# Reordering the attention steps of a hybrid attention and convolution trunk: a score between the two keys

### What is the reference?

```python
def mla_mixer(u, w_in, q_norm_g, kv_norm_g, w_q_up, w_kv_up, qn_g, kn_g, w_out, cos, sin):
    z = u @ w_in
    c_q, c_kv, k_rope, gate = jnp.split(z, [Q_LORA, Q_LORA + KV_LORA, Q_LORA + KV_LORA + QK_ROPE], axis=-1)
    q = (rmsnorm(c_q, q_norm_g) @ w_q_up).reshape(bsz, s_len, N_HEADS, QK_HEAD)
    kv = (rmsnorm(c_kv, kv_norm_g) @ w_kv_up).reshape(bsz, s_len, N_HEADS, QK_NOPE + V_HEAD)
    k_nope, v = kv[..., :QK_NOPE], kv[..., QK_NOPE:]
    k = jnp.concatenate([k_nope, broadcast(k_rope)], axis=-1)
    q = apply_rope_tail(rmsnorm(q, qn_g), cos, sin)
    k = apply_rope_tail(rmsnorm(k, kn_g), cos, sin)
    o = causal_block_attention(q, k, v).reshape(bsz, s_len, ATT_WIDTH)
    return (jax.nn.silu(gate) * o) @ w_out
```

### What does the change do?

In each attention step the order was key 2p, probabilities, key 2p+1, score, score. It becomes key 2p, probabilities, score, key 2p+1, score, on TensorE, ScalarE and VectorE alike; on ScalarE the first score's exponential now comes ahead of the second score's root spread. Key tiles go from four to three. The key sums are written into the bank of the pair's first key instead of the second's, so key 2p+2 waits for var_k where key 2p+3 did, and the first four sums no longer wait for the second key. Four sums, not six, stand between the score's products. Early on, the four products of the token totals (stat_done) move behind the first slot of cq, which now waits for one copy only; the rotation of the keys' rotary part moves from ahead of a weight split into the gate stage, in two parts; the query rotation is done in four quarters instead of two halves, and starts earlier.

```diff
-K_RING = 4
+K_RING = 3
-        K_BANK, SUMS_BANK, S_BANK, U_BANK, IDLE_BANK, E_BANK = 4, 5, 6, 4, 4, 4
+        K_BANK, FILL_BANK, SUMS_BANK, S_BANK, U_BANK, IDLE_BANK, E_BANK = 4, 5, 4, 6, 4, 4, 4
...
-            pe.wait_ge(x_summed, KT)
-
-            pe.wait_ge(c_taken_a, 1)
-            for t in range(TT):
-                mm = pe.matmul(banks[:, 1, STAT_COL + t:STAT_COL + t + 1], total[:, t * P:(t + 1) * P], ones[:, 0:1],
-                               start=True, stop=True)
-            mm.then_inc(stat_done, 1)
-
...
-            pe.wait_ge(c_taken_a, 2)
-            pe.wait_ge(c_taken_v, 2)
+            pe.wait_ge(c_taken_a, 1)
             for q in range(SPC):
                 dense_slot("cq", 0, q, DENSE["cq"], (xo_hi, xo_lo), TOK)
+                if q == 0:
+                    pe.wait_ge(x_summed, KT)
+                    for t in range(TT):
+                        mm = pe.matmul(banks[:, 1, STAT_COL + t:STAT_COL + t + 1], total[:, t * P:(t + 1) * P],
+                                       ones[:, 0:1], start=True, stop=True)
+                    mm.then_inc(stat_done, 1)
...
-                if h >= 2 and h % 2:
+                if h >= 2 and h % 2 == 0:
 
                     pe.wait_ge(var_ready, K_ROOT + h // 2)
...
                 if m == 0:
-                    pe.wait_ge(k_squared, 2 * p + 2)
-
-                    pe.wait_ge(k_split, 2 * p + 2)
+                    pe.wait_ge(k_split, 2 * p + 1)
+                if m % TT == 0:
+                    pe.wait_ge(k_squared, 2 * p + m // TT + 1)
...
-                    if between:
+                    if between and m < TT:
                         key_sum(p, m)
                 if between:
-                    for m in range(len(products), 2 * TT):
+                    for m in range(TT, 2 * TT):
                         key_sum(p, m)
...
-                if p < PAIRS:
-                    keys(2 * p + 1)
-                if p == 0:
-                    turn_queries(1, 1)
                 if p == STEPS - 1:
                     first_out(0)
...
                     score(2 * (p - SCORE_LAG), p)
+                if p < PAIRS:
+                    keys(2 * p + 1)
+                if p == 0:
+                    turn_queries(1, 1)
+                if 0 <= p - SCORE_LAG < PAIRS:
                     score(2 * (p - SCORE_LAG) + 1, p)
...
-                    spread_root(h)
+                    exponent(h)
                     spread_root(h + 1)
-                    exponent(h)
                     exponent(h + 1)
...
+                    if j == 0 and q == 1:
+                        sines_of_keys()
+                    if j == 0 and q == 3:
+                        cosines_of_keys()
...
-                if i == PAIRS // 2 + 1:
-                    rotate_queries(0)
+                if i == PAIRS // 2 - 1:
+                    rotate_queries(0, 0)
+                if i == PAIRS // 2:
+                    rotate_queries(0, 1)
+                if i == PAIRS - 1:
+                    rotate_queries(1, 0)
             rest_of_queries(0, QUERY_TURNS_AFTER[PAIRS - 1])
-            rotate_queries(1)
+            rotate_queries(1, 1)
```

More of the change, by code:

```diff
@@ L268, in build @@
              ("gap", 1792), ("y_nat", [P, CHUNK], F32),
-             ("kT_hi", [P, K_RING, T], F32R), ("kT_lo", [P, K_RING, T], F32R),
+             ("gap", 4096), ("kT_hi", [P, K_RING, T], F32R), ("kT_lo", [P, K_RING, T], F32R),
              ("q_one", [P, HEADS, TOK], F32R)],
@@ L331, in build @@
         banks = ctx.enter_context(nc.psum_tensor("banks", [P, 8, 512], F32))
-        K_BANK, SUMS_BANK, S_BANK, U_BANK, IDLE_BANK, E_BANK = 4, 5, 6, 4, 4, 4
+        K_BANK, FILL_BANK, SUMS_BANK, S_BANK, U_BANK, IDLE_BANK, E_BANK = 4, 5, 4, 6, 4, 4, 4
         STAT_COL = 300
+        SUMS_COL = 0
         def sems(*names):
@@ L402, in dense_bank @@
         def dense_bank(d):
-            return SUMS_BANK if d == DENSE["aout"] else d % 2
+            return FILL_BANK if d == DENSE["aout"] else d % 2
         def tile4(bank, width):
@@ L656, in turn_queries @@
                 if part:
-                    pe.wait_ge(q_roped, half + 1)
+                    pe.wait_ge(q_roped, 2 * half + 2)
                 for g in range(half * GROUPS // 2, (half + 1) * GROUPS // 2):
@@ L701, in key_sum @@
                 if m == 0:
-                    pe.wait_ge(k_squared, 2 * p + 2)
-                    pe.wait_ge(k_split, 2 * p + 2)
+                    pe.wait_ge(k_split, 2 * p + 1)
+                if m % TT == 0:
+                    pe.wait_ge(k_squared, 2 * p + m // TT + 1)
                 i, t = divmod(m, TT)
-                mm = pe.matmul(banks[:, SUMS_BANK, m:m + 1], squares[:, i, t * P:(t + 1) * P], ones[:, 0:1],
+                at = SUMS_COL + m
+                mm = pe.matmul(banks[:, SUMS_BANK, at:at + 1], squares[:, i, t * P:(t + 1) * P], ones[:, 0:1],
                                start=True, stop=True)
@@ L1133, in _ @@
                     round_probs(2 * (p - TURN_LAG) + 1)
[L1134 to L1137, removed]
                 if p == STEPS - 1:
@@ L1144, in _ @@
                 if 0 <= p - SCORE_LAG < PAIRS:
+                    spread_root(2 * (p - SCORE_LAG))
+                if p < PAIRS:
+                    round_keys(2 * p + 1)
+                if p == 0:
+                    round_queries(1, 1)
+                if 0 <= p - SCORE_LAG < PAIRS:
                     h = 2 * (p - SCORE_LAG)
-                    spread_root(h)
+                    exponent(h)
                     spread_root(h + 1)
-                    exponent(h)
                     exponent(h + 1)
@@ L1384, in _, with sines_of_keys, cosines_of_keys @@
             prefetch(slot_of("cq", 0, 2) + RING - 1)
-            step(dve.tensor_tensor(kr_tmp[:], kr_raw, r_x[:].unsqueeze(2).to_broadcast([P, TT, ROPE]), ALU.mult))
             once = kr_rot[:, :, 0, :]
[L1388 to L1392, removed]
+            def sines_of_keys():
+                step(dve.tensor_tensor(kr_tmp[:], kr_raw, r_x[:].unsqueeze(2).to_broadcast([P, TT, ROPE]), ALU.mult))
+                dve.tensor_tensor(once[:, :, 0:HALF], kr_tmp[:, :, HALF:], k_sin[:, :, 0:HALF], ALU.mult)
+                step(dve.tensor_tensor(once[:, :, HALF:], kr_tmp[:, :, 0:HALF], k_sin[:, :, HALF:], ALU.mult))
+            def cosines_of_keys():
+                step(dve.tensor_tensor(kr_tmp[:], kr_tmp[:], k_cos[:], ALU.mult))
+                step(dve.tensor_tensor(once, once, kr_tmp[:], ALU.add))
+                dve.tensor_copy(kr_rot[:, :, 1, :], once).then_inc(kr_ready, 1)
             for q in range(SPC):
@@ L1425, in _, with rotate_queries @@
                         dve.tensor_scalar(cq_nat[own], cq_nat[own], r_cq[own, 0:1], None, ALU.mult).then_inc(cq_normed, 1)
[L1427 to L1431, removed]
+            def rotate_queries(half, piece):
+                n = HEADS // 4
+                hs = slice(half * 2 * n + piece * n, half * 2 * n + (piece + 1) * n)
+                dve.wait_ge(dense_taken, DENSE["q"] + half * PAIRS // 2 + (piece + 1) * PAIRS // 4)
                 part, once = q_raw[own, hs, NOPE:], q_rot[own, hs, 0, :]
@@ L1522, in _ @@
                     prefetch(FIRST["kv_last"])
[L1523 to L1526, removed]
                 if p in Y_AT:
@@ L1532, in _ @@
                     scale_scores(2 * (p - SCORE_LAG))
+                if p < PAIRS:
+                    rest_of_keys(2 * p + 1)
+                if p == 0:
+                    rest_of_queries(1, 1)
+                if 0 <= p - SCORE_LAG < PAIRS:
                     scale_scores(2 * (p - SCORE_LAG) + 1)
@@ L1536, in _ @@
                     dve.wait_ge(sums_done, p + 1)
-                    dve.scalar_tensor_tensor(var_k[:], banks[:, SUMS_BANK, 0:2 * TT].rearrange("p (h t) -> p h t", h=2), 1.0 / QKH,
+                    dve.scalar_tensor_tensor(var_k[:], banks[:, SUMS_BANK, SUMS_COL:SUMS_COL + 2 * TT].rearrange("p (h t) -> p h t", h=2), 1.0 / QKH,
                                              ss_kr[:].unsqueeze(1).to_broadcast([P, 2, TT]), ALU.mult, ALU.add).then_inc(
```

### Where does the old version spend its time?

The page is one execution under the profiler, slowest core; times in us unless marked ns, Lnnn a source line. Parts: engine busy times, 40 slices in busy tenths (PEclk is TensorE's granted clock), DMA queues, the critical chain, the costliest instruction groups (busy, mean ns, idle before and its releaser), DMA issues.

```text
span 686.2 us, 8491 instructions; the slowest of 8 cores (669.1 to 686.2 us)
## 1 busy us (share of the span) xinstructions
PE 644.6 (94%) x3316; PEld 477.4 (70%) x3316; DVE 526.5 (77%) x561; ACT 469.3 (68%) x516; POOL 47.2 (7%) x39
## 2 busy tenths in 40 slices
PE   8999899999999999999989998899899998888995
PEld 8999556667888888856546565666666656567664
DVE  3796988786354464688587988978988879699996
ACT  4755777693655555656696866777767667887884
POOL 0000300003010000000010611000000000000000
PEclk9888999887999999988898888988988888899999
DMA  8974699995111114899999998999999999999990
GB/s 254 321 269 158 198 305 341 278 300 179 55 63 62 62 63 184 287 332 343 349 323 335 324 334 312 294 350 342 344 351 312 348 345 343 351 312 345 351 338 23
DMA packets 29334, 184.90 MB, mean 269 GB/s; under 512 B 3310, under 2 KB 4079, under 8 KB 8943
## 3 DMA queue, kind: packets, MB, share of 16 engines
q1 hardware_dynamic: 28784, 184.05, 80.1%
q10 hardware_dynamic: 511, 0.32, 0.2%
HBM read 183.83 MB, written 0.52 MB: 269 GB/s over the span
## 4 chain that ended last, share of the span: by engine, by line
PE 69%; DVE 20%; ACT 8%; issue 2%; POOL 0%; ACTq 0%; POOLq 0%; DVEq 0%
PE banks L555 18%; PE banks L557 18%; PE banks L556 18%; DVE w_lo L1253 15%; ACT w_hi L958 6%; PE banks L615 3%; PE banks L616 3%; PE banks L738 3%; PE banks L706 2%; PE banks L891 1%; PE banks L571 1%; PE banks L723 1%; DVE work L1599 1%; PE banks L752 1%; ACT banks L1046 1%
## 5 line engine op out<-in xcount | busy, mean ns | idle before, releaser
L1253 DVE TENSOR_TENSOR w_lo<-w_raw,w_hi 128x2048 fp32r<-128x2048 f32 (+2 forms) x98 | 213.2, 2183 | 55.5 <-ACT w_hi L958 55.0
L958 ACT ACTIVATE w_hi<-w_raw 128x2048 fp32r<-128x2048 f32 (+2 forms) x98 | 178.7, 1825 | 62.8 <-PE banks L557 42.6
L615 PE MATMUL banks<-w_hi,u_both 128*128 128x512 f32 x192 | 83.2, 433 | 17.2 <-DVE w_lo L1253 16.8
L616 PE MATMUL banks<-w_lo,u_both 128*128 128x512 f32 x192 | 79.2, 413 | 0.0
L615 PEld LDWEIGHTS banks<-w_hi,u_both 128*128 128x128 f32 x192 | 38.6, 201 | 34.2 <-DVE w_lo L1253 16.3
L1253 DVE TENSOR_TENSOR w_lo<-raw_keys,w_hi 128x2048 fp32r<-128x2048 f32 x22 | 50.0, 2289 | 10.0 <-ACT w_hi L958 9.8
L1253 DVE TENSOR_TENSOR w_lo<-raw_ct,w_hi 128x2048 fp32r<-128x2048 f32 x22 | 50.0, 2288 | 8.8 <-ACT w_hi L958 8.8
L1253 DVE TENSOR_TENSOR w_lo<-raw_queries,w_hi 128x2048 fp32r<-128x2048 f32 x22 | 49.9, 2287 | 7.1 <-ACT w_hi L958 6.9
L555 PE MATMUL banks<-w_hi,u_hi 128*66 128x512 f32 x128 | 55.0, 429 | 0.2 <-DVE w_lo L1253 0.2
L557 PE MATMUL banks<-w_hi,u_lo 128*66 128x512 f32 x128 | 54.8, 428 | 0.0
L556 PE MATMUL banks<-w_lo,u_hi 128*66 128x512 f32 x128 | 54.8, 428 | 0.0
(11 more groups left out here) (280 smaller groups left out, 1421.5 us busy)
## 6 DMA issues: line engine op xcount, KB each, us to landing
w_raw<-in_w_conv SPq DMA_DIRECT2D x27, 1024.0 KB, 10.2
w_raw<-in_w_gate SPq DMA_DIRECT2D x16, 1024.0 KB, 7.1
raw_queries<-in_w_conv SPq DMA_DIRECT2D x11, 1024.0 KB, 10.5
w_raw<-in_w_ple SPq DMA_DIRECT2D x10, 1024.0 KB, 15.0
raw_ct<-in_w_conv SPq DMA_DIRECT2D x10, 1024.0 KB, 11.5
raw_keys<-in_w_conv SPq DMA_DIRECT2D x10, 1024.0 KB, 10.5
w_raw<-in_w_aout SPq DMA_DIRECT2D x9, 1024.0 KB, 6.2
w_raw<-in_w_kv SPq DMA_DIRECT2D x7, 1024.0 KB, 8.3
```

The source lines that it names most:

```text
L615: pe.matmul(dst, still[0][:, k, :], mh, start=k == 0, stop=False)
L616: mm = pe.matmul(dst, still[0][:, k, :], ml, start=False, stop=k == KT - 1)
L958: act.activation(w_hi[:, s % RING, 0:WIDTH[s]], raw_slot(s), ACT.Copy).then_inc(weights_hi, 1)
L1253: dve.tensor_tensor(w_lo[:, s % RING, 0:WIDTH[s]], raw_slot(s), f32(w_hi[:, s % RING, 0:WIDTH[s]]), ALU.subtract).then_inc(weights_split, 1)
```

### How fast was the old version?

| | before |
|---|---|
| time, median of 3 runs | 682.86 us (681.59 to 684.12) |
| the profiled execution's own time | 688.08 us |
| its span, slowest of 8 cores | 686.2 us (669.1 to 686.2) |
| TensorE busy | 644.6 us (94%) |
| VectorE busy | 526.5 us (77%) |
| ScalarE busy | 469.3 us (68%) |
| DMA | 184.90 MB, mean 269 GB/s |
| chain that ended last | PE 69%, DVE 20%, ACT 8%, issue 2% |

### Faster or slower?

Change in run time: +1.7%.

| | before | changed |
|---|---|---|
| median of 5 runs each | 684.12 us | 696.83 us |
| quickest run | 681.59 us | 692.06 us |
| ratio to the kernel before | | 1.017, 95% interval 1.0118 to 1.0222 |
| the profiled execution, span | 686.2 us (669.1 to 686.2) | 695.0 us (682.7 to 695.0) |
| TensorE busy | 644.6 us | 637.8 us |

The busy times above are of the slowest core of each. On these two cores TensorE is busy for 618.6 and 620.3 us: the same work, and the time went mostly into waits.

A forecast was written before the change was run, and what follows sets the result against it. The prediction took TensorE as the bound where the change acts, with no idle time from 173 to 263 us. It summed 1.5 + 1.5 + 0.5 - 0.4 - 0.8 - 0.3 = 2.0 us gained, to 680.9 us, range 677.5 to 684.5.

The forecast's parts named there:

- Steps 1 and 2: Attention steps 1 and 2: var_k comes behind second score's scaling, key 2p+2 waits 0.4 us twice, 0.8 us lost.
- Later steps: Attention steps after step 2: values or mixing stand in between, so no further loss was counted.
- A new order inside the steps: Attention, 173 to 263 us: TensorE has no idle time, so reordering the same products gains nothing.
- The third key tile: Attention steps: the third key tile frees in time, since a score now stands between the two keys.
- Step 0: First attention step: sums need only the first key, 1.5 us less idle; 0.4 back for variance; 1.5 expected by clock.
- half a chance: Step 0: if the shorter gap keeps the clock up, sums and key 2 run some 3 us faster; 1.5 expected.
- the late totals: Early part: totals' products come behind a full weight slot, so the low part at 68.30 starts about 1.8 us later.
- the moved key rotation: Early part: rotation, some 2.1 us before 81.45, leaves the VectorE chain; set against the totals, 0.3 us lost.
- the query rotations: Early part: query rotations spread out give perhaps 0.5 us.
- The rest of the kernel: DMA-fed tail: passes on the 2.0 us gained, as its loads start when attention frees buffers.
- The strongest way to a slower kernel: Near 75 us: late total idles TensorE 1.8 us, clock falls; with variance waits 686.5 us. Slower by over 0.5%: 0.09.

### Why was the prediction wrong?

The prediction was 680.9 us, within half a per cent of before; measured was a ratio of 1.017, 1.012 to 1.022.

The main cause of the slowdown: the new order took work from between an operation and the one that needs its result, on two paths, and TensorE, which had hardly waited in the attention steps, now waits 11.1 us there. Putting both back (root spreads ahead of exponentials on ScalarE, the turn of y behind the second key) took the stretch from the first key to the last probabilities from 131.4 to 118.0 us, against 118.9 before, and the ratio to 0.985 (0.972 to 0.997), with everything else of the change in place. With the root spreads put back alone the stretch was 124.0 us, with the turn of y alone 127.8 us.

Point by point:

- *Steps 1 and 2: the next pair's first key waits 0.4 us for the variance, 0.8 us lost in all.* This step failed. The waits were 1.95 and 1.23 us, and behind each the granted clock read about 0.6, so steps 2 and 3 grew by 3.6 and 2.6 us. The number was read from the profile of before, where the second score's scaling starts as soon as the products end. There both root spreads stood ahead of both exponentials; the change puts the first exponential between them, and the scaling needs the second spread. With only that put back the waits were 0.36 us each: the 0.4 us was right for a kernel that this change did not make.
- *Later steps have values or mixing in between, so nothing is lost there.* This step failed too: it is true of the variance, and too narrow. In steps 5 and 7 the turn of y lost the second key's products that had stood ahead of it, and waited 2.06 to 2.08 us for a bank that VectorE freed late, behind a weight split of 2.29 us; the steps grew by 3.7 and 2.2 us. With the turn of y put back behind the key alone they took 14.0 us again, as before. In step 8 the values waited 3.0 us for the second root spread, behind the early exponential. Neither term was in the sum.
- *A new order inside the steps can gain nothing, as TensorE is busy throughout.* True as a bound on the gain. It says nothing on the loss: a fully busy engine is one whose inputs all come in time by some slack, and the change spent that slack.
- *The third key tile frees in time.* Right as far as seen: with both orders put back there were still three key tiles, and the stretch took 118.0 us against 118.9 before.
- *Step 0: 1.5 us less idle time, 0.4 back for the variance, and half a chance of 3 us by the clock.* The total came out right, in part by luck: up to step 1's sums the changed kernel took 2.6 us less on the core compared, against 2.6 forecast. The 1.5 us wait went. The variance cost 0.78 us, twice the forecast (0.59 us on core 4). The sums ran in 1.90 instead of 2.77 us, and the clock fell later, so that the twelve products of key 2 took 4.4 instead of 5.2 us. Half a chance was a fair price for the clock: it fell there on 6 of 8 cores before, on 11 of 16 in two profiles of the changed kernel, and on 1 of 8 with the root spreads put back, which leaves step 0 as it is.
- *Early on, the late totals cost 1.8 us and the moved key rotation saves 2.1, which was put down as 0.3 us lost; with 0.5 for the query rotations 0.2 us are gained.* The sign slipped: by its own figures the first two gain 0.3 us, and the three 0.8. What the early part is worth is not settled. With it undone the first key came 0.4 us earlier on one core and 1.0 to 2.9 us later on four others, and the quickest runs were 689.6 and 690.9 us, so it is no part of the loss that shows, and may have gained more than was forecast.
- *The rest of the kernel passes the attention's time on.* Right but for 2.1 us: it took 401.4 us before, 399.3 us after.
- *The strongest way to a slower kernel was named as a fall of the clock near 75 us.* It did not come: TensorE did wait 1.79 us there on core 0 of the changed kernel, but the clock read 1.00 from 70 to 82 us, there and on all other cores, in both profiles of the changed kernel. The falls that cost time were in the attention, behind waits that the prediction did not have.

### What carries over to other kernels?

When a step is moved on an engine, list for each operation what stood between it and the producer of each input, on every queue, and ask what stands there now. Durations read before the change hold only for operations whose queue neighbours stay. An idle gap of TensorE is priced with what the clock does behind it: steps 2 and 5 of this kernel lost nearly twice their wait.

### What did the runs show of the hardware?

- A wait of 1.2 to 2.1 us of TensorE was followed by a stretch at a granted clock of 0.50 to 0.62 in three of four places on the core read, and not in the fourth (1.00 behind a wait of 2.06 us). Which places these are holds over the cores: in two profiles of the changed kernel, read in the 3 us behind each wait, the clock fell on 16 of 16 cores behind 1.95 us, on 16 behind 1.2 us, on 15 behind the 2.06 us of step 5, but on 4 behind the 2.06 us of step 7 and on 4 behind the 3.0 us of step 8. So the length of a wait alone does not say what it costs. Nor is a place fixed: with the root spreads put back the clock fell on 4 of 8 cores in step 5 and on 7 of 8 in step 7, and on core 4 these steps took 16.29 and 17.74 us, against 17.75 and 16.29 us in the changed kernel. The same wait costs a step some 1.5 us more or less. The Trainium skill ("TensorE: Matmul & The Clock Gate", section "Part 1: The HAM clock gate (the "warmup" mystery)") names two levels of this gate, 1.2 and 2.4 GHz; the readings of 0.50 and 1.00 on these cores are these, and those between come from windows that hold both.
- Short waits can go either way too. In step 0 of the changed kernel key 2 waited 0.57 to 0.78 us, behind 1.90 us of one-column products, and the clock fell on 11 of 16 cores and held on 5. With both orders put back, steps 2 and 3 open with a wait of 0.36 us behind 0.95 us of such products: the clock held on all 8 cores behind the first, and fell on 3 of 8 behind the second.
- A table load of ScalarE took 1.28 us, as the Trainium skill ("ScalarE: Activation LUTs", section "What ACT_TABLE_LOAD costs") has it. It adds a drain of about 1.38 us to a switch of tables, which does not show here: the load started as the operation before it ended, and the exponential 0.02 us behind its end.
